# A decoder step's final store stage: eight PSUM banks, four half-stored row buffers, copies on two engines

**Trace summary.** How to read it: one execution, slowest core, us unless ns; L and a number is a source line. 1 busy time by engine, 2 the same in 40 slices (tenths; PEclk the granted TensorE clock), 3 DMA queues, 4 the chain that set the end, 5 groups by cost and what they waited for, 6 DMA issues and landing times. The chain is left out here.

```text
span 2819.7 us, 44920 instructions
## 1 busy us (share of the span) xinstructions
PE 2684.9 (95%) x17434; PEld 2558.0 (91%) x17434; DVE 1484.1 (53%) x2831; ACT 844.1 (30%) x1506; POOL 109.4 (4%) x135
## 2 busy tenths in 40 slices
PE   7999899789999999999999989979999999999997
PEld 7899755567899999999999989979999999999997
DVE  6679788896434444444444454352544444444444
ACT  5556576464313111111111141230411111111110
POOL 1300133000000000000000000000000000000000
PEclk9899999999999999999999999999999999999998
DMA  5313589500111111111111111111111111111111
GB/s 191 95 41 89 198 317 382 196 1 1 31 37 46 45 42 41 44 45 45 45 45 45 45 38 46 43 30 45 34 42 44 45 45 45 45 45 45 45 45 64
DMA packets 182247, 197.95 MB, mean 70 GB/s; under 512 B 14325, under 2 KB 154871, under 8 KB 173943
## 3 DMA queue, kind: packets, MB, share of 16 engines
q1 hardware_dynamic: 170279, 120.91, 14.2%
q0 software_dynamic: 11776, 75.50, 7.1%
q10 hardware_dynamic: 80, 0.02, 0.0%
HBM read 184.69 MB, written 11.73 MB: 70 GB/s over the span
## 5 line engine op out<-in xcount | busy, mean ns | idle before, releaser
L578 DVE TENSOR_TENSOR trunk_xT<-ffn_acc,trunk_xT 128x364 f32<-128x364 f32 x528 | 272.7, 533 | 164.5 <-PE ffn_acc L646 164.3
L646 PE MATMUL ffn_acc<-ffn_act_hi,trunk_w_hi 128*128 128x364 f32 (+1 forms) x1056 | 346.4, 328 | 3.5 <-DVE ffn_act_lo L544 3.5
L646 PE MATMUL ffn_acc<-ffn_act_lo,trunk_w_hi 128*128 128x364 f32 (+1 forms) x1056 | 348.0, 330 | 0.0
L646 PE MATMUL ffn_acc<-ffn_act_hi,trunk_w_lo 128*128 128x364 f32 (+1 forms) x1056 | 346.1, 328 | 0.0
L634 PE MATMUL ffn_acc<-ffn0x_x_hi,trunk_w_hi 128*128 128x364 f32 (+1 forms) x1032 | 338.5, 328 | 1.2 <-DVE ffn_norm_tmp L552 1.2
L634 PE MATMUL ffn_acc<-ffn1x_x_hi,trunk_w_hi 128*128 128x364 f32 (+1 forms) x1032 | 338.5, 328 | 1.2 <-DVE ffn_norm_tmp L552 1.2
L634 PE MATMUL ffn_acc<-ffn0x_x_hi,trunk_w_lo 128*128 128x364 f32 (+1 forms) x1032 | 338.4, 328 | 0.0
L634 PE MATMUL ffn_acc<-ffn1x_x_hi,trunk_w_lo 128*128 128x364 f32 (+1 forms) x1032 | 338.4, 328 | 0.0
L634 PE MATMUL ffn_acc<-ffn0x_x_lo,trunk_w_hi 128*128 128x364 f32 (+1 forms) x1032 | 338.0, 328 | 0.0
L634 PE MATMUL ffn_acc<-ffn1x_x_lo,trunk_w_hi 128*128 128x364 f32 (+1 forms) x1032 | 338.0, 328 | 0.0
L493 ACT ACTIVATE trunk_w_hi<-trunk_w_raw 128x1024 fp32r<-128x1024 f32 x130 | 136.7, 1051 | 415.1 <-PE ffn_acc L646 415.1
(11 more groups left out here) (407 smaller groups left out, 5150.8 us busy)
## 6 DMA issues: line engine op xcount, KB each, us to landing
trunk_w_raw<-in_ffn_w_gu SPq DMA_DIRECT2D x88, 512.0 KB, 3.9
trunk_w_raw<-in_ffn_w_down SPq DMA_DIRECT2D x44, 512.0 KB, 3.7
trunk_w_raw<-in_sg_w_in SPq DMA_DIRECT2D x16, 512.0 KB, 3.9
attxm_w_raw<-in_att_w_in SPq DMA_DIRECT2D x14, 512.0 KB, 6.1
search_row_buf<-r_kept SPq DMA_DIRECT2D x10, 512.0 KB, 3.7
x_kept<-x_xT SPq DMA_DIRECT2D x8, 544.0 KB
trunk_xT<-x_kept SPq DMA_DIRECT2D x8, 544.0 KB, 8.1
att_proj<-in_x_prompt SPq DMA_DIRECT2D x8, 512.0 KB, 7.5
```

The lines of the kernel that those rows point to most:

```text
L578: nc.vector.tensor_tensor(xT[:, o, a:a + w], banks[e % 6][:, 0:w], xT[:, o, a:a + w], ALU.add).then_inc(drained, 1)
L646: last = nc.tensor.matmul(banks[e % 6][:, 0:w], part[:, t * 512 + o * P:t * 512 + (o + 1) * P], (a_hi, a_lo)[m][:, t, a:a + w], start=(t = ...
```

**Old kernel.**

| what | value |
|---|---|
| time before, median of 3 | 2813.49 us (2811.13 to 2814.82) |
| profiled execution, its own time | 2821.48 us |
| its span | 2819.7 us |
| store stage, first transpose (PE, L769) | 2793.93 us from the span's start |
| last store (y_sample) issued | 2814.43 us |
| that store, issue to landing | 2.9 us |
| moved by DMA from 2793 us on | 4.48 MB, of it 4.46 MB by the store queue |
| copies L780, min/median/max | 673/681/692 ns, 18 of them |

**Computes.**

```python
for i in range(2):
    x = x + mixer_i(rms_norm(x, norm_mix[i]))      # layer 0: sparse attention; layer 1: gated MLP mixing
    h = rms_norm(x, norm_ffn[i])
    gate, up = split(h @ w_gu[i], 2)
    x = x + (silu(gate) * up) @ w_down[i]
y_prompt, y_sample = x[:1024], x[1024:]            # (1, 1024, 1024) and (8, 8, 1024), one row a token
```

**Change tried.** TensorE turns into eight banks, so that it waits for the copy of four tiles ago. VectorE copies the first half of each tile and ScalarE the second, into four row buffers instead of two, and each half is stored by a DMA of its own (128 rows of 2 KB) as soon as it is copied. Every half of every buffer has its own semaphore: twelve in place of four.

```diff
-        y_nat = S.sb("y_nat", [P, 2, D])
-        tr = [S.ps(f"tr{i}", [P, 512]) for i in range(4)]
-        turned, copied = S.sem("turned"), S.sem("copied")
-        stored = [S.sem("stored0"), S.sem("stored1")]
+        y_nat = S.sb("y_nat", [P, DEEP, D])                      # DEEP, HALF = 4, D // 2
+        tr = [S.ps(f"tr{i}", [P, 512]) for i in range(8)]
+        turned = [S.sem("turned0"), S.sem("turned1")]
+        copied = [S.sem("copied0"), S.sem("copied1")]
+        stored = [[S.sem(f"stored{n}_{h}") for h in range(2)] for n in range(DEEP)]
         rows = lambda n: P if n < TILES - 1 else NS
+        dst = lambda n, h: (yp[n] if n < TILES - 1 else ys)[:, h * HALF:(h + 1) * HALF]
+        def copy_tile(eng, n, h, run):
+            eng.wait_ge(turned[h], n + 1)
+            if n >= DEEP:
+                eng.wait_ge(stored[n % DEEP][h], 16 * (n // DEEP))
+            run(y_nat[0:rows(n), n % DEEP, h * HALF:(h + 1) * HALF], tr[2 * (n % 4) + h][0:rows(n), :]).then_inc(copied[h], 1)
...
-                    if n >= 2:
-                        pe.wait_ge(copied, 2 * (n - 2) + h + 1)
+                    if n >= 4:
+                        pe.wait_ge(copied[h], n - 3)
                     for q in range(4):
-                        last = nc.tensor.transpose(tr[2 * (n % 2) + h][0:rows(n), q * P:(q + 1) * P],
+                        last = nc.tensor.transpose(tr[2 * (n % 4) + h][0:rows(n), q * P:(q + 1) * P],
...
-                    last.then_inc(turned, 1)
+                    last.then_inc(turned[h], 1)
...
-                for h in range(2):
-                    dve.wait_ge(turned, 2 * n + h + 1)
-                    if n >= 2:
-                        dve.wait_ge(stored[n % 2], 16 * (n // 2))
-                    nc.vector.tensor_copy(y_nat[0:rows(n), n % 2, h * 512:(h + 1) * 512],
-                                          tr[2 * (n % 2) + h][0:rows(n), :]).then_inc(copied, 1)
+                copy_tile(dve, n, 0, lambda o, i: nc.vector.tensor_copy(o, i))
+
+        @block.scalar
+        def _(act):
+            for n in range(TILES):
+                copy_tile(act, n, 1, lambda o, i: nc.scalar.activation(o, i, ACT.Copy))
...
-                sp.wait_ge(copied, 2 * n + 2)
-                sp.dma_start(yp[n] if n < TILES - 1 else ys, y_nat[0:rows(n), n % 2, :]).then_inc(stored[n % 2], 16)
-            for s in range(2):
-                sp.wait_ge(stored[s], 16 * ((TILES + 1 - s) // 2))
+                for h in range(2):
+                    sp.wait_ge(copied[h], n + 1)
+                    sp.dma_start(dst(n, h), y_nat[0:rows(n), n % DEEP, h * HALF:(h + 1) * HALF]).then_inc(stored[n % DEEP][h], 16)
+            for n in range(DEEP):
+                for h in range(2):
+                    sp.wait_ge(stored[n][h], 16 * ((TILES + DEEP - 1 - n) // DEEP))
```

More of the change, by code:

```diff
@@ L753, in store_stage @@
     TILES = SEQ // P + 1
+    DEEP, HALF = 4, D // 2
     with Scope(nc, "store") as S:
-        y_nat = S.sb("y_nat", [P, 2, D])
-        tr = [S.ps(f"tr{i}", [P, 512]) for i in range(4)]
-        turned, copied = S.sem("turned"), S.sem("copied")
-        stored = [S.sem("stored0"), S.sem("stored1")]
+        y_nat = S.sb("y_nat", [P, DEEP, D])
[3 more added lines that the diff above has]
+        stored = [[S.sem(f"stored{n}_{h}") for h in range(2)] for n in range(DEEP)]
         rows = lambda n: P if n < TILES - 1 else NS
+        dst = lambda n, h: (yp[n] if n < TILES - 1 else ys)[:, h * HALF:(h + 1) * HALF]
         block = S.block()
+        def copy_tile(eng, n, h, run):
[3 more added lines that the diff above has]
+            run(y_nat[0:rows(n), n % DEEP, h * HALF:(h + 1) * HALF], tr[2 * (n % 4) + h][0:rows(n), :]).then_inc(copied[h], 1)
         @block.tensor
```

**Forecast.** TensorE (11.5 us), nearly equalled by DMA data (11.2), was to bound the store stage; copy 0.7, landing 2.9, rows and buffers 0.7, semaphores 0.5 ended stores near 2810.3. Gain 6.5 of 2813.49: 2807.0 us, range 2803.5 to 2811.0.

**After the run.** The edit hardly moved the run time (-0.31%).

The kernel takes 2804.0 us (median of 9 runs, 2801.1 to 2810.3) against 2813.61 us before (9 runs, 2811.1 to 2814.8). The ratio is 0.9969, 95% interval 0.9960 to 0.9978, so 8.7 us faster (6.2 to 11.3). The profiled execution took 2807.15 us, span 2805.4 us.

What follows compares the result with a forecast made beforehand.

Steps and rivals of the forecast that it cites:

- the 2.7 us landings leave the loop: Store stage: with four row buffers, the 2.7 us store waits no longer sit in the copy loop.
- the DMA data becomes a bound: Store stage: moving 4.46 MB at 400 GB/s takes 11.2 us, nearly the same as TensorE's 11.5 us.
- eight more semaphores cost 0.5 us at the end: Closing work: clearing eight more semaphores adds 0.5 us.
- 6.5 us off this stretch: Store stage and closing: stores end at about 2810.3 instead of 2817.3, 7.0 less 0.5 us gained.
- TensorE as the bound: Store stage: 18 transpose groups of 0.64 us, 11.5 us, from 2793.93 to about 2805.5, set the pace.
- 0.7 for rows and buffers: Store stage: 0.7 us added for 2 KB rows and for buffers tile 4 wants before the first store lands.
- The sum by the data: Store stage: first issue near 2795.3, 0.8 to first data, 11.2 of data, up to 2 us lateness: 2807.3 to 2809.5.
- The up to 2 us for an engine that finishes late: Store stage: up to 2 us for the late DMA engine that made the first store take 4.88 us.
- The rival that the prediction named: Store stage: 2 KB pieces take as long as 4 KB, 18 of 1.3 us, kernel about 2817.5; slower given 0.06.
- the halved copy time: Store stage: copy per tile halves, VectorE 0.65 us and ScalarE 0.60 us side by side.

**Why the prediction was right, and where a step of it missed.**

**The main cause.** Before, the last stage ran at the pace of a loop round two row buffers: two copies on VectorE, 1.3 us, the landing of a 512 KB store, 2.7 us, and hand-overs, 4.1 us for two tiles, during which the DMA engines idled half of the time. The change takes that loop off the path. Giving the old kernel four row buffers and nothing else cut the stretch from the first transpose to the end of the run from 25.8 to 18.6 us; the full change has 18.8. The prediction said this: the 2.7 us landings leave the loop, the DMA data becomes a bound, eight more semaphores cost 0.5 us at the end. It gave 6.5 us off this stretch; 7.0 were measured, and the closing work, once all engines have met, grew from 2.1 to 2.7 us. TensorE's granted clock is not behind the gain. Before, it was at 0.50 in parts of the stage, and after, at 1.00 as long as there were transposes; but before, one copy waited for a transpose, the first, 1.0 us, and all other waits of the copies were four for a landing, 8.5 us in all.

**Buffers are not the only way out.** With all other parts of the change but two buffers kept, the stretch was 19.5 us. The old kernel with half-tile stores alone had 20.3, with a second copying engine alone 23.2. Each shortens the same loop: to 2.9 us by halves (one copy in place of two, landing 2.1 us in place of 2.7), to 3.5 us by two engines. The parts do not add up, 7.2 + 5.5 + 2.6 us for 7.0 together, because the loop can only be removed once; behind it the DMA data is the bound.

**What the prediction had wrong: TensorE as the bound.** It took 18 groups of four transposes at 0.64 us each, 11.5 us, as the first limit. The 0.64 us was the first group with its start and end; in a row, 16 transposes took 1.95 us, and the 72 were started within 7.8 us. TensorE bounds nothing here. The error of the step is the reading of one lone group's length as a pace: it contains the 0.27 us that the last transpose takes from start to end, and in a row of groups that time overlaps the next one. The end came out nearly the same by luck, because the other bound it named, the data, is about as long.

**A slip in the sum.** From 2809.1, where TensorE's groups, the copy and the landing end, the prediction comes to 2810.3 for the end of the stores by adding 0.7 for rows and buffers and the 0.5 for the semaphores; it then takes the 0.5 off the gain once more. Counted once, the stores end at 2809.8, 15.9 us from the first transpose, and 7.0 us are gained. Measured were 15.8 and 7.0. That fit is luck too, as it hangs on the 11.5 us of TensorE. The sum by the data, 1.4 us to the first issue, 0.8 to the first data and 11.2 of data, has no term for the landing after the last byte, about 0.6 us here. Nor has it the slow last tile (below). The up to 2 us for an engine that finishes late did not come as such: with four buffers alone the first store still took 4.83 us, but the engines moved other data meanwhile. What the full change had was a pause of 0.7 us at about 40 GB/s, around the end of a second issue of 1.41 us.

**The data rate.** The prediction took 4.46 MB at 400 GB/s, 11.2 us, plus 0.7 us for shorter rows and the buffers. With rows of 2 KB the stores ran at 382 GB/s (11.7 us), with whole-tile stores of 4 KB rows at 408 (10.9 us); row length and number of stores change together here, so which of them costs the 6% is not shown. That version, four buffers and two copying engines with one store per tile, had the shortest stretch, 17.6 us, though its timed runs (2804.38 us, 5 of them) are not to be told from those of the full change. The rival that the prediction named, that a 2 KB row costs as much as one of 4 KB, would have halved the rate and did not happen.

**Parts that carry nothing here.** With VectorE alone copying, in otherwise the full change, the stretch was 18.5 us, as short as with two engines: one half every 0.6 us keeps ahead of the data, 0.69 us a half at 381 GB/s. The prediction set the halved copy time among the gains; once four buffers are there, it is none in this stretch. The whole time of that version does not bear this out: it gained 3.7 us (0.8 to 6.5), less than the 7.3 by which its stretch is shorter. Its one trace is of its fastest run, so this stays open. The eight banks carry nothing either: the kernel with four buffers alone has four banks.

**The time.** 2807.0 us was predicted, with 2803.5 to 2811.0; 2804.0 was measured, 8.7 us below before by the ratio (6.2 to 11.3). The stretch that the change touches explains 7.0. The other 1.7 is inside the interval and not traced: the first transpose of the stage came at anything from 2779.9 to 2793.9 us in nine traces whose code ahead of it computes the same (2793.9 and 2790.2 in two of the kernel before). In the first pair 7.3 us of difference arose ahead of the stage, all of it before the prompt attention's first output product (527.6 against 520.3 us). Over the nine traces that point lies between 517.6 and 527.6 us, and the way from there to the last stage takes 2262.3 to 2266.7: most of the scatter arises in the first fifth of the execution. Within one kernel, slow executions show a lower mean granted clock: 0.984 and 0.985 in the three fastest of the full change, 0.981 in its three slowest. Which of the two brings the other is not shown, and the traced pair does not follow it (0.982 before, 0.981 after). What makes the early stages scatter was not tried.

**The landing.** In the two-buffer loops, with one store or two in flight, a 512 KB store landed 2.69 us after its issue and one of 256 KB 2.09 us, which is why halves shorten the loop by more than a copy. The Trainium skill, "DMA: Bandwidth & Descriptors", section "Anatomy of one DMA" (for DMAs issued from GpSimd), gives one DMA as about 2.0 us fixed plus the bytes at 436 GB/s; by that 512 KB would take an estimated 3.2 us and 256 KB 2.6 us. Here, issued from SyncE, both landed 0.5 us sooner, with the same 0.6 us between them. The traces thus agree on the difference between the two sizes and not on the fixed part. The same section says that completion dominates the fixed part, not setup. Here the larger part lies ahead of the data: the last store before, issued at 2814.43, moved data from 2815.5 to 2816.8 us and landed at 2817.3, 1.1 us ahead of the data and 0.5 behind it.

**What to carry to other kernels.**

When a chain repeats "copy, landing, copy, landing" over a small ring of buffers and the DMA share is half, divide the loop's length by the tiles in one round, here 4.1 / 2 = 2.05 us, and set it against the time of one tile's data, here about 1.3. Where the loop is longer, deepen the ring, or cut the pieces so that each round holds less, and take whichever is cheapest, since the second adds almost nothing to the first. If the buffers can be deepened, keep the rows long and the stores few: behind the loop the data rate decides, and each extra semaphore is cleared at the end. For a change in a short last stage, compare the stage's own length in the traces; in two traces of the same kernel it repeated to 0.1 us where the whole execution differed by 3.7.

**What the runs showed of the hardware that was not expected.**

- The issue of a store took 332 ns before and a median of 642 ns after, where the buffers allow eight half-tile stores in flight and the DMA engines are full. With at most four whole-tile stores in flight and the engines as full, the median was 348 ns, the longest 713. The chain of waits of the full change names the issuing queue, though the engines' busy share of 1.01 says that data fills the time.
- A second store issued close behind the first can hold the queue. Issued 0.41 us after it, its issue took 1.41 us in the full change (1.35 with two buffers); 0.60 us after it, 0.78 with VectorE alone in the full change and 0.36 with half stores in the kernel before; 1.2 us after it, 0.36. What holds it was not tried.
- The first store of the stage landed late in the kernel before and in its near variants: 4.88 and 4.89 us in two traces, 4.83 with four buffers alone, 4.57 with two engines alone, 4.03 for a half tile with half stores alone. In the second profile of the kernel before, here from 2790 to 2798.5 us in 40 slices of 0.21 us, both stores' bytes are moved at about 386 GB/s and then 19 to 39 GB/s trickle for 2 us more:

```profile
GB/s 0 0 0 0 0 0 0 0 0 0 0 39 0 0 270 501 347 386 405 347 366 405 366 386 424 366 193 19 39 19 19 39 19 19 39 19 19 0 0 0
```

  By the rate, 386 / 16 = 24 GB/s for one of sixteen engines, that is an estimated one or two of them finishing behind the others. In the full change no store took over 3.6 us. What delays them was not tried.
- The last tile, 64 rows in place of 128, moves at half the rate: 202 GB/s from 2815.5 to 2816.8 us in the kernel before, with the engines nearly as busy (0.92) as at 406 GB/s for whole tiles (0.99). Its 256 KB took as long as the 512 KB of a whole tile, 1.3 us.
- Semaphores cost time at the end: from the point where all engines have met to the end of the span 2.1 us with four in the stage, 2.2 with six, 2.4 with eight, 2.7 with twelve, about 0.07 us each.
